# Three norms woven into the products beside them, with the inverse root applied afterwards

## The chip, the cores and the metric

The kernel runs on one core of a Trainium2 chip. The metric is the device time of one execution in microseconds, as the median over runs. The engines are TensorE (PE, with its weight loads PEld), VectorE (DVE), ScalarE (ACT), GpSimd (POOL), and SyncE (SP), which issues DMAs. Each takes its instructions in order and waits on semaphores for the others.

## The reference, cut to what matters

Two transformer blocks for 256 tokens of width 2048, all in float32. The parts around the change are these:

```
h = x + mixed @ w_out                                    # mixed: two recurrent mixers
q = rmsnorm(h, norm_xattn) @ wq                          # 4 heads of 512
s = einsum(q, k) * 512 ** -0.5                           # k, v from the memory tokens
h = h + softmax(s) @ v  (all heads) @ wo
hn = rmsnorm(h, norm_mlp)
h = h + square(relu(hn @ mlp_w_up)) @ mlp_w_down         # width 8192
x2 = rmsnorm(h, norm_final)
y = x2 @ w_in_2                                          # q, k, v, gate of two attentions
out = layernorm(2 ** 0.25 * x2 + attention(y) @ w_out_2)
```

`rmsnorm(x, g)` is `x * rsqrt(mean(x * x) + eps) * g` per token. The inverse root is thus one number per token, and a product is linear in it: it can be applied before the product or to its result. `square(relu(.))` takes it out as its square.

## The kernel before, in words

All matrix products run as three products in a fast float32 format: each operand is split into a head (the rounded value) and a rest (the difference). Weights are streamed in blocks of 512 columns; `block_table` numbers them (`B_OUT` is w_out, `B_Q` the query weights, `B_WO` the cross attention's output weights wo, `B_MLP` the feed-forward weights in four quarters, each of four up and four down blocks, `B_IN2` the second block's input weights, `B_OUT2` its output weights). A block has 8 halves of 256 rows each. Per half, ScalarE copies the weights as heads (`scalar_split`, L641), VectorE subtracts the rests (`vector_split`, L648), and PE does the products: 24 of 128x256 where the result is turned (`flip`, tokens along the columns, L676), 12 of 128x512 where it is not (L679). The splits run four halves ahead (`RING`). Products go to two banks, `ps[0]` and `ps[1]`; whoever empties a bank raises `bank_read`, and the first product of the next block waits for that. `pieces(b)` lists a block's pieces (half, bank, columns) and all engines walk through them as generators, which is how other work is woven in between. In each engine's program the order is fixed by hand; for the last attention it is a string in `ORDER`, one letter for a step of a chain and a number for repeats.

h stands in SBUF with tokens on the partitions. For a product it is needed turned. `scalar_norm` and its counterparts do one norm as a stage of its own, for norms 2, 3 and 4 (xattn, mlp, final):

- ScalarE squares both token tiles with a running sum (`scalar_squares`, L737), GpSimd makes the inverse root (L742, L745), VectorE makes a diagonal of it (`vector_diagonals`, L751). For norm 4, VectorE instead multiplies h by the root and the gain in place (L2321).
- PE turns h in 64 products against the diagonal, or against the identity for norm 4 (`tensor_turn`, L767), in eight pairs of column tiles over six banks.
- ScalarE writes the heads of the turned h into `operand` (`scalar_heads`, L778), VectorE the rests (`vector_rests`, L790 and L792). The next block's first product waits for the last rest (`rests(u)`).

Cross attention: head n's scores, softmax and values (`tensor_cross`, `scalar_cross`, `vector_cross`) are woven into the query block of head n + 1 by `beside`, which spreads the five steps of `XA_STEPS` evenly over the pieces. The last head has no block beside it and runs alone. Its steps: PE's scores (L1745), VectorE's maxima (L1789, L1791), ScalarE's exponentials (L1767), VectorE's division (L1794, L1796), PE's transposes (L1752), a copy (L1772), PE's values (L1758), and a copy into `xo` (L1777). After it all of `xo` is split into heads and rests (L856, L863), and only then the products of wo begin. Before the blocks of w_out, ScalarE's queue issues three DMAs one behind the other: x into `h` (L2214), the stored k (L2217) and v (L2218).

Results of w_out, wo and w_down blocks are added to h by VectorE (`vector_add_to_h`, L724; L726 where h is scaled as well). In the last attention ScalarE keeps q, k and v (L716), and gates take a tanh (L1966) and then VectorE's product (L1989), which releases the bank. A pair of heads: scores on PE (L1845), addition of the bias on VectorE (L1889), maxima, exponentials, division (L1904), transposes (L1852), values (L1860), gating (L1910).

Of the kernel before, what the change touches and what calls it, by code (L numbers as in the profile page):

```python
# [15 lines left out]
P = 128  # L16
D = 2048
T = 256
# [149 lines left out]
def pieces(b):  # L168
# [7 lines left out]
XA_STEPS = ("scores", "maxima", "normalise", "values", "outputs")  # L176
# [41 lines left out]
            "3wa14wa4wawa2wa9wa4wawa2wca9wcwa3wc2wa10wcwa14w"  # L218
        ),
        "tensor": (  # L220
            "82ba6ba2ba2b2a31b2a2b2a7ba2ba2b2a7ba3ba2ba46ba6ba2ba2b2a31b2a2b2a7ba2ba2b2a7ba3ba2ba46bca6bc3bc2b2c5"
            "baba2b2a25bcbc2bc10b2a2ba53bca6bc3bc2b2c5baba2b2a15bc2bc2bc3ba3ba2ba48b"
        ),
        "scalar": (
            "7sksk7sksk7skskasas2a5sksks2as2asasas2asaskask2a7sksk7skskasas2a5sksks2as2asasas2asaskask2a6sk2sk7sk"
            "skcscs2cs2as2a3skskscscs2csasas2asksk7sksk7skskcscs2cs2as2a3sks4kcscscscasasa2sask20s"
        ),
        "vector": (
            "24s3asa6sksk3as2a2s4asa2s4asa2sa15s3asa6sksk3as2a2s4asa2s4asa2sa15s3cscsas3a4sksk2cscs2cs2ascas2a2sa"
            "17s3cscsas3a4sks4k4csacsasasacs2ka3sa3s2k6s2k6s3k2s3ksks3ks9k"  # L230
# [5 lines left out]
def merge(**chains):  # L236

    order = []
    for n, (name, (steps, first, last)) in enumerate(chains.items()):
        for i, step in enumerate(steps):  # L240
            order.append((first + (last - first) * i / len(steps), n, i, name, step))
    return [(name, step) for _, _, _, name, step in sorted(order)]


def beside(b, steps, first):

    n = len(pieces(b))
    return merge(block=(pieces(b), 0.0, 1.0), chain=(steps, first / n, 1.0 - 1.0 / n))
# [11 lines left out]
def walk(order, **chains):  # L260


    for chain in chains.values():
        next(chain)
    times = ""
    for letter in order.replace("\n", "").replace(" ", ""):
        if letter.isdigit():
            times += letter
            continue
        for _ in range(int(times or 1)):  # L270
            next(chains[letter], None)
        times = ""
    for letter, chain in chains.items():
        assert next(chain, "end") == "end", letter

# [72 lines left out]
class Program:  # L348
# [21 lines left out]
    def tiles(self, room):  # L370
# [13 lines left out]
        self.diag = take("diagonals", P, NT, P)  # L384
        self.a_dt = take("a_log_dt_bias", P, 2, GDN_H)
# [29 lines left out]
        self.xk, self.xv, self.xo = take("xa_k_T", P, KT, T), take("xa_v", P, NT, D), take("xa_o_T", P, KT, T)  # L415
        self.qh, self.vh = take("xa_head_q_T", P, XD // P, T), take("xa_head_v", P, NT, XD)
# [3 lines left out]
        room.at = later  # L420
# [3 lines left out]
        room.at = later  # L424
# [75 lines left out]
    def semaphores(self):  # L500
# [30 lines left out]

        self.split_act, self.split_dve = nc.alloc_semaphore("split_heads_made"), nc.alloc_semaphore("split_rests_made")
# [35 lines left out]
        self.x_dve = marks("cross_vector", "v", "max", "neg", "inv", "norm")  # L568
# [3 lines left out]
        self.tanh_made = nc.alloc_semaphore("gate_tanh_made")  # L572
# [76 lines left out]

    def tensor_block(self, b, needs=None):  # L650

        pe, block = self.pe, BLOCKS[b]
        head_x, rest_x = self.hid if block.hidden else self.operand
# [65 lines left out]
    def vector_add_to_h(self, b, scale=None):  # L719
        def keep(g):  # L720
            self.dve.wait_ge(*self.block_made(b, g))
            part = self.h[:, g, BLOCKS[b].col:BLOCKS[b].col + COLS]
            if scale is None:
                i = self.dve.tensor_tensor(part, part, self.ps[g][:, :], ALU.add)  # L724
            else:
                i = self.dve.scalar_tensor_tensor(out=part, in0=part, scalar=scale, in1=self.ps[g][:, :],  # L726
                                                  op0=ALU.mult, op1=ALU.add)
            i.then_inc(self.bank_read[g], 1)
        return keep
# [24 lines left out]
    def tensor_turn(self, u, x, by):  # L754

        self.pe.wait_ge(*self.n_dve.at("scale", u))
        for pair in range(KT // 2):
            bank = self.ps[2 + pair % 6]
            if u == 0 and pair == 5:
# [4 lines left out]
            for c in range(2):  # L764
                for t in range(NT):
                    ct = 2 * pair + c
                    m = self.pe.matmul(bank[:, c * T + t * P:c * T + (t + 1) * P], x[:, t, ct * P:(ct + 1) * P], by(t),  # L767
                                       start=True, stop=True)
            m.then_inc(*self.n_pe.inc(f"t{pair}", u))

    def scalar_heads(self, u, gain, free):
        for pair in range(KT // 2):
            self.act.wait_ge(*self.n_pe.at(f"t{pair}", u))
            if pair == 0 and free:
                self.act.wait_ge(*free)
            for c in range(2):
                ct = 2 * pair + c
                i = self.act.activation(self.operand[0][:, ct, :], self.ps[2 + pair % 6][:, c * T:(c + 1) * T], ACT.Copy,  # L778
                                        scale=1.0 if gain is None else self.pcol(gain, ct))
            i.then_inc(*self.n_act.inc(f"h{pair}", u))  # L780

    def vector_rests(self, u, gain):
        for pair in range(KT // 2):
            self.dve.wait_ge(*self.n_act.at(f"h{pair}", u))
            for c in range(2):
                ct = 2 * pair + c
                src = self.ps[2 + pair % 6][:, c * T:(c + 1) * T]
                out, h = self.operand[1][:, ct, :], self.operand[0][:, ct, :].bitcast(F32)
                if gain is None:
                    i = self.dve.tensor_tensor(out, src, h, ALU.subtract)  # L790
                else:
                    i = self.dve.scalar_tensor_tensor(out=out, in0=src, scalar=self.pcol(gain, ct), in1=h, op0=ALU.mult,  # L792
                                                      op1=ALU.subtract)
            i.then_inc(*self.n_dve.inc(f"r{pair}", u))
# [939 lines left out]
    def tensor_cross(self, n):  # L1734
# [6 lines left out]
        if n:  # L1741
            pe.wait_ge(*A.at("o", n - 1))
# [12 lines left out]
        pe.wait_ge(*A.at("t", n))  # L1755
        for c in range(XD // P):
            for k in range(NT):
                m = pe.matmul((b2, b3)[c // 2][:, (c % 2) * T:(c % 2 + 1) * T], self.vh[:, k, c * P:(c + 1) * P],  # L1758
# [3 lines left out]
    def scalar_cross(self, n):  # L1762
# [3 lines left out]
        for i in range(NT):  # L1766
            a = act.activation(self.e[:, i, :], self.ps[2][:, i * T:(i + 1) * T], ACT.Exp, scale=XD ** -0.5,  # L1767
# [6 lines left out]
        act.wait_ge(*E.at("o", n))  # L1774
        for c in range(2):
            at = n * (XD // P) + 2 * c
            a = act.activation(half_tile(self.xo[:, at:at + 2, :]), self.ps[4 + c][:, :], ACT.Copy)  # L1777
        a.then_inc(*M.inc("o", n))

    def vector_cross(self, n):  # L1780
        dve, M, E, A = self.dve, self.x_dve, self.x_pe, self.x_act
        yield "scores"
        dve.wait_ge(self.kv_in.sem, 32)
        if n:
            dve.wait_ge(*E.at("o", n - 1))
        dve.tensor_copy(self.vh[:, :, :], self.xv[:, :, n * XD:(n + 1) * XD]).then_inc(*M.inc("v", n))
# [4 lines left out]
        dve.tensor_scalar(self.mx[:, :], self.mx[:, :], -XD ** -0.5, None, ALU.mult).then_inc(*M.inc("neg", n))  # L1791
# [5 lines left out]
            .then_inc(*M.inc("norm", n))  # L1797

# [80 lines left out]
    def vector_pair(self, s, n, turn):  # L1879
# [4 lines left out]
        for a in range(2):  # L1884
# [4 lines left out]
            inc(dve.tensor_tensor(x, x, b[a][:, :].rearrange("p (t j) -> p t j", t=NT), ALU.add), f"add{a}")  # L1889
# [17 lines left out]

        for g in range(2):
            dve.wait_ge(self.bank_read[g], self.pair_made(s, n) + 2)
# [20 lines left out]
    def tensor_around(self):  # L1930
        for b in range(B_IN2, B_OUT2):
            yield from self.tensor_block(b, {0: self.n_dve.at("r7", 4)} if b == B_IN2 else None)
        for c in range(4):
            yield from self.tensor_block(B_OUT2 + c, {2 * k: (self.split_dve, 9 + k) for k in range(3)})
        for c in range(4):
            yield from self.tensor_block(B_OUT2 + 4 + c, {0: (self.split_dve, 12)})
# [11 lines left out]
    def scalar_around(self):  # L1948
        act = self.act
        two_rows = lambda x, at: half_tile(x[:, at:at + 2, :])  # L1950
        read = None
        for b in range(B_IN2, B_OUT2):
            part, c = (b - B_IN2) // 8, IN2_ORDER[(b - B_IN2) % 8]
            tiles = self.part[part]
            for g in range(2):
                yield b, g
                if c < 4:
                    self.scalar_keep(b, lambda g: two_rows(tiles["qk"], 4 * c + 2 * g))(g)
                elif c < 6:
                    self.scalar_keep(b, lambda g: tiles["v"][:, g, (c - 4) * COLS:(c - 3) * COLS])(g)  # L1960
# [437 lines left out]
```

## Time and profile before

| what | us |
|---|---|
| median of 3 runs (lowest, highest) | 2543.13 (2541.38, 2543.59) |
| profiled execution, its own time | 2542.27 |
| span of the profiled execution | 2541.0 |
| granted TensorE clock, mean | 0.983 |

The span is the time from the first to the last instruction that the profiler recorded; the profiled execution's own time lies 1.3 us above it. A stage's table gives, for each stretch, an engine's busy time and its number of instructions. PE's busy time counts a product from issue to its modelled end, and products overlap, so rates are read from the distance of their starts. A granted clock of 1.00 is 2.4 GHz, 0.50 is 1.2 GHz.

### The profile page before, as it was taken

What the parts mean: (1) busy time and instruction counts of PE and PEld (TensorE: products, weight loads), DVE (VectorE), ACT (ScalarE), POOL (GpSimd) and SP (SyncE); (2) the same over time, 40 slices, a digit from 0 to 9 for tenths busy, and PEclk for the clock granted to TensorE, in tenths of its full rate; (3) what the DMA queues carried; (4) which work ended last, traced back from release to release, by engine and by line L of the source; (5) the groups of instructions that cost most, each with busy time, mean ns of one, the idle gap of its engine ahead of it and who ended that gap; (6) DMA issues with size and microseconds to landing.
All of it is one profiled execution on the core that took longest, in us unless ns stands there. A gap on an engine that the chain in (4) does not pass through costs nothing.

```text
span 2541.0 us, 42707 instructions
## 1 busy us (share of the span) xinstructions
PE 2414.0 (95%) x18682; PEld 2155.6 (85%) x18682; DVE 1367.8 (54%) x1933; ACT 1076.8 (42%) x1626; POOL 163.9 (6%) x200
## 2 busy tenths in 40 slices
PE   7999999999999898979899999999999899999995
PEld 6999999888887678967897997997997789899874
DVE  5478685566555543334444444444444455656566
ACT  5435444444444334333443443443443344444442
POOL 0011111211211000000010010000000000000001
PEclk9999999999999998989899999999999999999998
DMA  7545354434434753425355555555555455556543
GB/s 231 173 139 191 117 174 127 157 118 129 134 127 137 258 184 100 132 85 191 123 184 184 182 183 184 183 185 183 182 188 183 144 174 181 181 184 175 175 157 125
DMA packets 233334, 415.75 MB, mean 164 GB/s; under 512 B 28409, under 2 KB 49404, under 8 KB 231868
## 3 DMA queue, kind: packets, MB, share of 16 engines
q1 hardware_dynamic: 213708, 385.39, 47.3%
q10 hardware_dynamic: 19440, 27.64, 3.1%
q8 instruction: 147, 2.41, 0.4%
q14 instruction: 39, 0.32, 0.0%
HBM read 402.41 MB, written 18.44 MB: 166 GB/s over the span
## 4 chain that ended last, share of the span: by engine, by line
PE 88%; DVE 5%; ACT 3%; issue 2%; ACTq 0%; SPq 0%; DMA 0%; POOL 0%; DVEq 0%; POOLq 0%
PE bank L676 46%; PE bank L679 28%; ACT weights_head L641 2%; DVE weights_rest L648 2%; PE bank L767 1%; PE bank L1419 1%; PE bank L1429 1%; PE bank L1426 1%; PE bank L1845 1%; DVE h L724 1%; PE bank L1758 1%; PE bank L1860 1%; PE bank L1852 1%; PE bank L1745 1%; PE bank L1128 1%
## 5 line engine op out<-in xcount | busy, mean ns | idle before, releaser
L648 DVE TENSOR_TENSOR weights_rest<-weights_raw,weights_head 128x1024 fp32r<-128x1024 f32 (+1 forms) x696 | 852.1, 1226 | 919.6 <-ACT weights_head L641 917.9
L641 ACT ACTIVATE weights_head<-weights_raw 128x1024 fp32r<-128x1024 f32 (+1 forms) x696 | 734.2, 1056 | 1086.6 <-PE bank L676 576.9
L676 PE MATMUL bank<-operand_head,weights_head 128*128 128x256 f32 x3248 | 952.1, 293 | 14.4 <-issue 5.4
L676 PE MATMUL bank<-operand_rest,weights_head 128*128 128x256 f32 x3248 | 922.0, 284 | 0.0
L676 PE MATMUL bank<-operand_head,weights_rest 128*128 128x256 f32 x3248 | 921.6, 284 | 0.0
L676 PEld LDWEIGHTS bank<-operand_head,weights_head 128*128 128x128 f32 x3248 | 624.6, 192 | 39.4 <-issue 17.9
L676 PEld LDWEIGHTS bank<-operand_rest,weights_head 128*128 128x128 f32 x3248 | 625.4, 193 | 0.6
L676 PEld LDWEIGHTS bank<-operand_head,weights_rest 128*128 128x128 f32 x3248 | 624.6, 192 | 0.0
L679 PE MATMUL bank<-weights_head,operand_head 128*128 128x512 f32 x640 | 259.0, 405 | 25.9 <-issue 11.5
L679 PE MATMUL bank<-weights_rest,operand_head 128*128 128x512 f32 x640 | 252.0, 394 | 0.0
L679 PE MATMUL bank<-weights_head,operand_rest 128*128 128x512 f32 x640 | 251.9, 394 | 0.0
L679 PE MATMUL bank<-weights_head,mlp_hidden_head 128*128 128x512 f32 x512 | 203.1, 397 | 4.3 <-DVE h L724 4.3
L679 PE MATMUL bank<-weights_rest,mlp_hidden_head 128*128 128x512 f32 x512 | 202.3, 395 | 0.0
L679 PE MATMUL bank<-weights_head,mlp_hidden_rest 128*128 128x512 f32 x512 | 202.2, 395 | 0.0
L679 PEld LDWEIGHTS bank<-weights_head,operand_head 128*128 128x128 f32 x640 | 121.5, 190 | 60.8 <-issue 21.1
L679 PEld LDWEIGHTS bank<-weights_head,operand_rest 128*128 128x128 f32 x640 | 121.5, 190 | 26.4
L679 PEld LDWEIGHTS bank<-weights_rest,operand_head 128*128 128x128 f32 x640 | 121.7, 190 | 23.0
L679 PEld LDWEIGHTS bank<-weights_head,mlp_hidden_head 128*128 128x128 f32 x512 | 96.0, 187 | 32.0 <-DVE weights_rest L648 9.2
L679 PEld LDWEIGHTS bank<-weights_head,mlp_hidden_rest 128*128 128x128 f32 x512 | 96.0, 187 | 23.5
L679 PEld LDWEIGHTS bank<-weights_rest,mlp_hidden_head 128*128 128x128 f32 x512 | 96.0, 187 | 22.7
L2361 POOL TENSOR_TENSOR mlp_relu<-mlp_relu 128x512 f32<-128x512 f32 x32 | 35.3, 1103 | 625.2 <-ACT mlp_relu L716 625.2
L1657 DVE TENSOR_TENSOR rw_rkv_tanh_or_inverse<-rw_rkv_tanh_or_inverse,bank 128x512 f32<-128x512 f32 (+1 forms) x40 | 25.4, 634 | 39.4 <-PE bank L1429 39.4
(365 smaller groups left out, 1906.5 us busy)
## 6 DMA issues: line engine op xcount, KB each, us to landing
weights_raw<-in_w_in_dram SPq DMA_DIRECT2D x120, 1024.0 KB, 5.3
weights_raw<-in_mlp_w_up_dram SPq DMA_DIRECT2D x64, 1024.0 KB, 5.2
weights_raw<-in_mlp_w_down_dram SPq DMA_DIRECT2D x64, 1024.0 KB, 5.1
weights_raw<-in_w_out_dram SPq DMA_DIRECT2D x32, 1024.0 KB, 5.1
weights_raw<-in_xattn_wk_dram SPq DMA_DIRECT2D x16, 1024.0 KB, 6.6
weights_raw<-in_xattn_wv_dram SPq DMA_DIRECT2D x16, 1024.0 KB, 5.2
weights_raw<-in_xattn_wq_dram SPq DMA_DIRECT2D x16, 1024.0 KB, 5.1
weights_raw<-in_xattn_wo_dram SPq DMA_DIRECT2D x16, 1024.0 KB, 5.1
```

What stands on the lines that cost most here:

```text
L641: self.act.activation(head, raw, ACT.Copy).then_inc(self.head_made, 1)
L648: self.dve.tensor_tensor(rest, raw, head.bitcast(F32), ALU.subtract).then_inc(self.rest_made, 1)
L676: m = pe.matmul(bank[:, o:o + T], w[:, k, c * P:(c + 1) * P], x[:, kt, :], **kw)
L679: m = pe.matmul(bank[:, :], x[:, kt, g * P:(g + 1) * P], w[:, k, :], **kw)
L724: i = self.dve.tensor_tensor(part, part, self.ps[g][:, :], ALU.add)
L767: m = self.pe.matmul(bank[:, c * T + t * P:c * T + (t + 1) * P], x[:, t, ct * P:(ct + 1) * P], by(t), start=True, stop=True)
L1128: pe.matmul(b2[r, i * C:(i + 1) * C], self.xq[r, 1, i, :], self.yy[r, i, :], start=True, stop=True)
L1419: m = pe.matmul(bx[r, n * C:(n + 1) * C], self.lvr[l % 2][r, n, :], self.xr[r, n, :], start=True, stop=True)
L1426: pe.matmul(by[r, n * C:(n + 1) * C], self.qr[r, n, :], self.yr[r, n, :], start=True, stop=True)
L1429: m = pe.matmul(by[r, (4 + n) * C:(5 + n) * C], self.yr[r, n, :], self.qr[r, n, :], start=True, stop=True)
L1745: m = pe.matmul(b0[:, i * T:(i + 1) * T], self.qh[:, c, i * P:(i + 1) * P], self.xk[:, n * (XD // P) + c, :], start=c == 0, stop=c == XD / ...
L2361: pool.tensor_tensor(r, r, r, ALU.mult).then_inc(self.m_pool, 1)
```

## The change

**Norms 2, 3 and 4** are no longer stages. As soon as a block has finished 512 columns of h, these columns (part c) are squared, turned and split during the next block: squares at half 1 (`scalar_follow_squares`), turn at half 2 (`tensor_follow`, 16 transposes into banks 6 and 7), heads at half 3 (`scalar_follow_heads`), rests at half 4 (`vector_follow_rests`). The last part is turned in the block that reads it, whose halves wait for the parts that they need (`follow_needs`). h is turned without the inverse root. The heads and rests go to a second operand (`self.second`) for `B_Q` and the up blocks, and to `operand` for `B_IN2`. For norm 4 VectorE first multiplies the part by norm_final (`vector_follow_gain`).

**The inverse root** is made from four partial sums (`vector_follow_sum`, `gpsimd_follow`) and is applied later: in the cross attention as the scale of the exponentials and of the maxima; in the feed-forward part as its square, where the down products are added to h; in the last attention to v by ScalarE's keep, to k and the gates by VectorE with the root spread over all partitions (`tensor_wide`, `rstd_wide`), to the query side where the scores are added to the bias (two instructions in place of one), and to h where the first output products are added.

**Cross attention.** The steps stand at pieces given by hand (`CROSS`). The last head is woven into the first block of wo (`LAST_CROSS`), whose halves wait for the head that they read. Outputs are written as heads straight into `operand`, and VectorE subtracts rests per head. The copy of v's columns (`vh`) goes.

**DMAs.** The loads of k and v are issued at the start of w_out's second and third block. norm_final is loaded before the feed-forward part.

The core of the diff (a line of "..." marks what is left out):

```diff
+CROSS = {"tensor": Among(scores=1, normalise=19, values=24), "scalar": Among(maxima=7, normalise=17, outputs=28),
+         "vector": Among(maxima=4, normalise=10, outputs=30)}
+LAST_CROSS = {"tensor": Among(scores=2, normalise=8, values=10), "scalar": Among(maxima=4, normalise=8, outputs=10),
+              "vector": Among(maxima=3, normalise=5, outputs=11)}
+def along(chain, at):
+    at = dict(at)
+    for step in chain:
+        if step[0] in at:
+            yield "along", step[0]
+            at.pop(step[0])()
+        yield step
...
+    def tensor_follow(self, u, c):
+        M, V = self.f_pe[u], self.f_dve[u]
+        if u == 4:
+            self.pe.wait_ge(*V.at(f"g1_{c}"))
+        else:
+            self.part_made(self.pe, u, c)
+        for k in range(2):
+            bank = self.ps[6 + k]
+            if c:
+                self.pe.wait_ge(*V.at(f"r{k}_{c - 1}"))
+            for j in range(2):
+                at = (4 * c + 2 * k + j) * P
+                for t in range(NT):
+                    m = self.pe.transpose(bank[:, j * T + t * P:j * T + (t + 1) * P], self.h[:, t, at:at + P], self.c("ident"))
+            m.then_inc(*M.inc(f"t{k}_{c}"))
+    def vector_follow_gain(self, c):
+        dve, M = self.dve, self.f_dve[4]
+        self.part_made(dve, 4, c)
+        dve.wait_ge(self.gain_in.sem, 16)
+        cols = slice(c * COLS, (c + 1) * COLS)
+        for t in range(NT):
+            dve.wait_ge(*self.f_act[4].at(f"sq{t}_{c}"))
+            dve.tensor_tensor(self.h[:, t, cols], self.h[:, t, cols], self.fin_gain[:, cols], ALU.mult) \
+                .then_inc(*M.inc(f"g{t}_{c}"))
...
 # vector_pair: the scores are added to the bias
-            inc(dve.tensor_tensor(x, x, b[a][:, :].rearrange("p (t j) -> p t j", t=NT), ALU.add), f"add{a}")
+            for i in range(NT):
+                last = dve.scalar_tensor_tensor(out=x[:, i, :], in0=b[a][:, i * T:(i + 1) * T], scalar=self.rstd[:, i:i + 1],
+                                                in1=x[:, i, :], op0=ALU.mult, op1=ALU.add)
+            inc(last, f"add{a}")
...
 # vector_around: k (c in 2, 3) and gates (c in 6, 7)
+                yield b, g, "scale"
+                dve.wait_ge(*self.f_act[4].at("wide"))
+                dve.wait_ge(*self.block_made(b, g))
+                dve.tensor_tensor(to, heads2(self.ps[g][:, :]), bc(self.rstd_wide[:, :].unsqueeze(1), P, 2, T), ALU.mult) \
+                    .then_inc(self.bank_read[g], 1)
...
+    def follow_needs(self, u):
+        return {half: self.f_dve[u].at(f"r{half % 2}_{half // 2}") for half in range(8)}
...
 # tensor_program
+        follow = lambda u, c: {2: lambda: self.tensor_follow(u, c)} if c >= 0 else {}
         for c in range(4):
-            run(self.tensor_block(B_OUT + c, {2 * k: (self.split_dve, k + 1) for k in range(4)}))
-        self.tensor_turn(2, self.h, diag)
-        run(self.tensor_block(B_Q, {0: rests(2)}))
+            run(along(self.tensor_block(B_OUT + c, {2 * k: (self.split_dve, k + 1) for k in range(4)}), follow(2, c - 1)))
+        run(along(self.tensor_block(B_Q, self.follow_needs(2)), follow(2, 3)))
         for n in range(1, XH):
-            weave(beside(B_Q + n, XA_STEPS, 1), block=self.tensor_block(B_Q + n), chain=self.tensor_cross(n - 1))
-        run(self.tensor_cross(XH - 1))
-        for c in range(4):
-            run(self.tensor_block(B_WO + c, {0: (self.split_dve, 8)}))
-        self.tensor_turn(3, self.h, diag)
+            weave(CROSS["tensor"].order(B_Q + n), block=self.tensor_block(B_Q + n), chain=self.tensor_cross(n - 1))
+        rows = {2 * n: self.x_dve.at("rest", n) for n in range(XH)}
+        weave(LAST_CROSS["tensor"].order(B_WO), block=self.tensor_block(B_WO, rows), chain=self.tensor_cross(XH - 1))
+        for c in range(1, 4):
+            run(along(self.tensor_block(B_WO + c), follow(3, c - 1)))
...
 # scalar_program
         for c in range(4):
-            run(self.scalar_block(B_OUT + c))
-        self.scalar_norm(2, "norm_xattn", B_Q)
+            run(along(self.scalar_block(B_OUT + c), {**follow(2, c - 1), **({0: (load_k, load_v)[c - 1]} if c in (1, 2) else {})}))
```

## Rows read from the trace of the kernel before

**Rows 1.** The page's busy line: busy us, share of the span, instructions.
```profile
PE 2414.0 (95%) x18682; PEld 2155.6 (85%) x18682; DVE 1367.8 (54%) x1933; ACT 1076.8 (42%) x1626; POOL 163.9 (6%) x200
```
**Rows 2.** Table of stretches: feed-forward part, first attention stretch.
```profile
core 0: us, PE busy (x) PEld busy (x) DVE busy (x) ACT busy (x) POOL busy (x), PEclk, DMA share, GB/s
...
1233.00:1972.00 739.00, 732.24 (x4608) 656.78 (x4608) 350.92 (x321) 305.54 (x321) 35.30 (x32) 1.00 0.56 181
...
1992.00:2245.00 253.00, 248.92 (x1865) 231.14 (x1866) 133.25 (x168) 113.97 (x174) 0.00 (x0) 1.00 0.55 172
```
**Rows 3.** PE's waits, 952 to 1992 us: us in total, times, longest.
```profile
PE bank L767 <- DVE diagonals L751: 13.3, 2, 6.7
PE bank L1752 <- DVE xa_weights L1796: 11.8, 4, 3.0
PE bank L767 <- DVE h L2321: 10.8, 1, 10.8
PE bank L679 <- issue: 7.0, 1, 7.0
PE bank L679 <- DVE h L724: 5.7, 15, 0.4
PE bank L676 <- issue: 5.4, 3, 1.9
```
**Rows 4.** PE's timeline: first turn, end of queries, start of wo, third turn.
```profile
958.48 10.00 PE L767 MATMUL bank<-diagonals,h 128*128 128x128 f32 x64 [6.66 <-DVE diagonals L751]
...
1101.08 0.28 PE L676 MATMUL bank<-operand_head,weights_rest 128*128 128x256 f32 x1
...
1122.70 0.76 PE L679 MATMUL bank<-weights_head,operand_head 128*128 128x512 f32 x1 [7.03 <-issue]
...
1981.60 8.79 PE L767 MATMUL bank<-constants,h 128*128 128x128 f32 x64 [10.78 <-DVE h L2321]
```
**Rows 5.** Table of stretches: behind the first turn, behind a softmax wait.
```profile
970.00:974.00 4.00, 3.64 (x18) 3.67 (x19) 0.26 (x1) 0.00 (x0) 0.00 (x0) 0.60 0.02 4
...
1046.00:1052.00 6.00, 5.36 (x25) 5.36 (x26) 1.15 (x2) 1.65 (x2) 0.00 (x0) 0.50 0.13 9
```
**Rows 6.** PE's timeline: the attention's transposes and the products behind.
```profile
2098.42 1.04 PE L1852 MATMUL bank<-constants,att_scores 128*128 128x128 f32 x8
2099.21 0.36 PE L676 MATMUL bank<-operand_head,weights_head 128*128 128x256 f32 x1
2099.41 0.28 PE L676 MATMUL bank<-operand_rest,weights_head 128*128 128x256 f32 x1
2099.53 0.28 PE L676 MATMUL bank<-operand_head,weights_rest 128*128 128x256 f32 x1
```
**Rows 7.** The page's split lines; ScalarE's timeline: a square, an exponential.
```profile
L648 DVE TENSOR_TENSOR weights_rest<-weights_raw,weights_head 128x1024 fp32r<-128x1024 f32 (+1 forms) x696 | 852.1, 1226 | 919.6 <-ACT weights_head L641 917.9
L641 ACT ACTIVATE weights_head<-weights_raw 128x1024 fp32r<-128x1024 f32 (+1 forms) x696 | 734.2, 1056 | 1086.6 <-PE bank L676 576.9
...
952.82 1.90 ACT L737 ACTIVATE junk<-h 128x2048 bf16<-128x2048 f32 x1
...
1106.91 0.47 ACT L1767 ACTIVATE xa_weights<-bank,xa_max 128x256 f32<-128x256 f32 x1 [3.97 <-DVE xa_max L1791]
```
**Rows 8.** The chain of waits, a cross head's scores: start, us.
```profile
996.55 3.45 PE bank L1745 x16
```
**Rows 9.** ScalarE's queue and PE's timeline in w_out's first block.
```profile
862.00 8.66 ACTq L2218 DMA_DIRECT2D xa_v<-v_store  x1
...
873.20 0.50 PE L679 MATMUL bank<-weights_head,operand_head 128*128 128x512 f32 x1 [2.74 <-DVE weights_rest L648]
```
**Rows 10.** Attention: VectorE's groups by form, 1992 to 2420; a PE wait.
```profile
L1889 DVE TENSOR_TENSOR att_scores<-att_scores,bank 128x512 f32<-128x512 f32 x22 | 15.0, 684 | 3.2 <-DMA att_scores<-t_store 2.2 <-PE bank L1845 1.0
L1910 DVE SCALAR_TENSOR_TENSOR att_qk_T_a<-bank,att_gate_T_a 128x256 f32<-128x256 f32 x8 | 3.4, 420 | 0.3
...
PE bank L676 <- DVE att_gate_T_a L1989: 2.7, 4, 1.1
```

More of the change, by code:

```diff
@@ L173, in pieces @@
     return [(half, g, c) for half in range(block.halves) for g, c in ends]
-XA_STEPS = ("scores", "maxima", "normalise", "values", "outputs")
+FOLLOW = {2: ("norm_xattn", B_OUT, B_Q), 3: ("norm_mlp", B_WO, B_MLP), 4: (None, B_IN2 - 4, B_IN2)}
 ORDER = {
@@ L233, with __init__, order @@
 }
[L236 to L248, printed above, removed]
+class Among:
+    def __init__(self, **places):
+        self.places = places
+    def order(self, b):
+        out, steps = [], sorted(self.places.items(), key=lambda place: place[1])
+        for n, piece in enumerate(pieces(b)):
+            out += [("chain", step) for step, place in steps if place == n]
+            out.append(("block", piece))
+        return out + [("chain", step) for step, place in steps if place >= len(pieces(b))]
 def weave(order, **chains):
@@ L648, in vector_split, with operand_of @@
         self.dve.tensor_tensor(rest, raw, head.bitcast(F32), ALU.subtract).then_inc(self.rest_made, 1)
+    def operand_of(self, b):
+        if BLOCKS[b].hidden:
+            return self.hid
+        return self.second if B_Q <= b < B_WO or B_MLP <= b < B_IN2 else self.operand
     def tensor_block(self, b, needs=None):
         pe, block = self.pe, BLOCKS[b]
-        head_x, rest_x = self.hid if block.hidden else self.operand
+        head_x, rest_x = self.operand_of(b)
         steps = pieces(b)
@@ L1797, in vector_cross @@
             .then_inc(*M.inc("norm", n))
+        yield "outputs"
+        dve.wait_ge(*A.at("o", n))
+        for c in range(2):
+            at = n * (XD // P) + 2 * c
+            last = dve.tensor_tensor(half_tile(self.operand[1][:, at:at + 2, :]), self.ps[4 + c][:, :],
+                                     half_tile(self.operand[0][:, at:at + 2, :]).bitcast(F32), ALU.subtract)
+        last.then_inc(*M.inc("rest", n))
     def pair_made(self, s, n):
@@ L2229, in scalar_program @@
-        act.wait_ge(*self.block_used(B_WO))
-        act.wait_ge(*self.x_act.at("o", XH - 1))
-        self.scalar_split_rows(self.xo[:, :, :], 0)
-        for c in range(4):
-            run(self.scalar_block(B_WO + c))
-        self.scalar_norm(3, "norm_mlp", B_MLP)
+        weave(LAST_CROSS["scalar"].order(B_WO), chain=self.scalar_cross(XH - 1), block=self.scalar_block(B_WO))
+        for c in range(1, 4):
+            run(along(self.scalar_block(B_WO + c), follow(3, c - 1)))
+        act.wait_ge(*self.x_dve.at("rest", XH - 1))
@@ L2268, in scalar_program @@
                            accum_out=self.ss[:, i:i + 1]).then_inc(*self.l_act.inc(f"sq{i}"))
-    def scalar_norm(self, u, gain, b):
-        for g in range(NT):
-            self.act.wait_ge(self.bank_read[g], b)
-        self.scalar_squares(u, self.h)
-        self.scalar_heads(u, gain, self.block_used(b))
     def vector_program(self):
```

323 lines of the change are left out of this document (215 added, 108 removed).

## The prediction

> **What bounds the kernel now.** I read the page's busy line first: TensorE (PE) is busy 95% of the span, the next engine 54% [rows 1]. Then a table of stages: in the feed-forward stretch PE is idle 7 us of 739, at full clock, and in the first attention stretch 4 of 253 [rows 2]. So nearly all there is to win lies where PE stands still between 952 and 1992 us, and the list of PE's waits there says where [rows 3]. Three kinds belong to the three norms of h (the "turns", L767): 13.3 us for the diagonals (two turns), 10.8 us for the scaled h (the third), and 5.4 us behind the three turns, before the first product ("issue": in the code, the wait for the last rest). 11.8 us are four waits of the cross heads' transposes for their softmax weights (L1752). 7.0 us is PE standing still after the last head, while xo is copied and split. Last I took the places one by one from PE's timeline [rows 4]. The turn itself is PE work that sits on the path as a lump: 10.0, 10.0 (the second reads like the first) and 8.8 us.
>
> A cost that the waits don't show is the clock. Behind these waits the granted clock is at its lower level (1.2 GHz) for a while: 18 matmuls in 3.64 us behind the first turn [rows 5]; the pitch of such matmuls at 2.4 GHz is 0.12 us (the last two starts of rows 6). 18 x 0.12 = 2.2, so 1.5 us are lost. The stretches from 1011, 1083, 1122 and 1233 us repeat this (1.2 to 1.5 lost); the one from 1046 us loses 5.36 - 25 x 0.12 = 2.4 [rows 5].
>
> **Part 1: the three turns go in among the blocks' pieces.** Removed: waits of 13.3 + 10.8 + 5.4 = 29.5 [rows 3], and the lumps, 10.0 + 10.0 + 8.8 = 28.8 [rows 4]: 58.3 us. Behind the first two turns the low clock goes too, 2 x 1.5 = 3.0.
>
> Kept: 64 transposes per norm, now 16 at a time, four times. Eight of the attention's transposes start at 2098.42 and the product behind them at 2099.21 [rows 6]: 0.79 us, 0.10 each; changing back costs 0.1 (0.20 to the next start instead of 0.12). So 64 x 0.10 + 4 x 0.1 = 6.8 per norm, 20.4 in all. The other bound is the turn as it was, 10 per norm and some 10 us more in all. I take 0.10: same operation, in a running stream. Each norm also gets an ordinary block boundary back, where PE waits 0.4 us for the addition to h (15 such waits make 5.7 [rows 3]): 1.2.
>
> Do the parts make new waits? For norms 2 and 3, part c is turned at half 2 of the next block, when its additions are long done: that block's own first products wait for them. ScalarE squares at half 1 and copies four heads at half 3; VectorE makes four rests at half 4. A half lasts 739/256 = 2.9 us (32 blocks of 8 halves) [rows 2]; in it ScalarE's split takes 1.06 and VectorE's 1.23 [rows 7], and weights are split four halves ahead, so a split that is 2 us late makes nobody wait. The last part is asked for by follow_needs at halves 6 and 7 of B_Q, B_MLP or B_IN2: transposes at half 2, heads behind half 2's split, rests behind half 3's, done near the end of half 4. Over a half of room: nothing. The inverse root, some 1.5 us of GpSimd as an estimate (the first wait of rows 4, 6.66, holds it with the squares), is not asked for before the softmax or the first w_down block: nothing; without that cover it would lie on the path.
>
> Norm 4 does make a wait. Its part must be multiplied by norm_final before PE may turn it. Counted from the end of half 0: ScalarE's split 1.1; two squares of 128x512 at 0.67 (between 0.47 for 256 columns and 1.90 for 2048 [rows 7]) and the accumulator's read, to 2.6; VectorE's split ends at 2.35, two multiplications of 0.69 at 3.1 and 3.8. PE comes to half 2 after 2.8 to 2.9. Wait 1.0, in three blocks: 3.0 us (bounds 0, and 3 x (1.0 + 1.5) = 7.5 if each brings the low clock; a wait of 2.74 us in rows 9 brought none, the next products start 0.23 apart). Queued behind it on VectorE is a split with halves of lead. Part 3's turn is two halves behind the block's end: nothing. tensor_wide is 4 small products, 0.5.
>
> Part 1: 58.3 + 3.0 - 20.4 - 1.2 - 3.0 - 0.5 = 36.2 us.
>
> **Part 2: cross heads 0 to 2.** PE's transposes move from piece 13 of 32 to 19, the values from 19 to 24. The chain behind the scores, from the end of half 0: ScalarE's split 1.06, VectorE's 1.23, maxima 0.7 and a column-sized step 0.2, exponentials 1.1, ScalarE's next split 1.06 and VectorE's 1.23 (they stand ahead in order), reciprocal and weights 0.9: 7.5 us. Piece 19 is 15 pieces of 6 x 0.12 behind half 0: 10.8. So the wait goes (three of the four in 11.8: 8.9 [rows 3]), and with it the low clock, 1.5 + 2.4 + 1.2. What is late next: at a block's end ScalarE has a split, two copies of outputs and the keep of bank 0 in line, 1.06 + 3 x 0.67 = 3.1, against 2.9: 0.2 in three blocks. Part 2: 14.0 - 0.6 = 13.4.
>
> **Part 3: the last head among w_out's pieces** (those of the cross attention's wo). From the end of the last query block (1101.08 + 0.28) to the first product of wo (1122.70) are 21.3 us [rows 4]. At full clock PE's own work in it is scores 3.45 [rows 8], values 3.45 (as many products of the same size), four transposes 0.45: 7.35. The copy of xo and its split go; outputs are written straight as heads, rests subtracted once per head. In the new order scores stand before half 1, transposes three halves on (8.6 us; a chain of some 6), values before half 5; from their end two copies of 0.67 and two subtractions of 0.68, 2.7 us, against half 5's 2.8: 0.2 for a wait, 0.3 for changing back. Saved 21.3 - 7.85 = 13.45, and the low clock behind it, 1.5: 14.9.
>
> **Part 4: loads of k and v.** Before, ScalarE issues the copies of h, k and v one behind the other; the third takes 8.66 us, in which it splits nothing, and PE waits 2.74 for a rest [rows 9]. Now k is issued at the start of w_out's second block and v at the third's, 8 halves apart. I take short issues; if 8.66 comes back it meets weights split four halves (11 us) ahead, and costs about 1. Saved 2.7 (bound 1.7).
>
> **Part 5: attention.** Sixteen multiplications by rstd_wide (0.68) come to VectorE, 11 us, and the addition of the scores becomes two of 128x256 at 0.42 instead of one at 0.68 [rows 10]: 0.16 x 32 = 5 us. VectorE is busy 133 of 253 us there [rows 2], so this is hidden but for some boundaries: k's banks are now released behind VectorE's split, some 0.2 later, in 4 blocks. Against that, a gate's bank no longer waits for tanh before it is released; PE waited 2.7 us in 4 places for that in part a [rows 10]. I take 0 (bounds -3, all gate waits gone, and +8, half of VectorE's 16 us seen by PE).
>
> **Sum.** 36.2 + 13.4 + 14.9 + 2.7 + 0 = 67.2. The profiled execution took 2542.3 (its span and 1.3 around it), 0.9 under the median of the runs. 2542.3 - 67.2 = 2475.1, on the median's footing 2476; 1 more for changes of operand that I can't see: **2477**.
>
> **Rivals.**
> 1. *Waits stay in the blocks.* Engines take their instructions in order. If the cross heads' wait remains (13.4 lost), or each of the eight parts of norms 2 and 3 makes PE wait 1.0 to 1.5 as in norm 4: 2485 to 2491. For it: norm 4 does so by my own count. Against it: 3.3 us of slack in the cross blocks, no multiplication ahead of the turn in norms 2 and 3.
> 2. *The transposes run at the low level.* If 16 in a row take 0.2 each and what follows restarts low: 16 x 0.1 + 1.5 = 3.1 us, 12 times, 37 us: 2514. For it: the start of each old turn, whose 64 take 10.0. Against it: eight in a row at 0.10, in a stretch granted 1.00 [rows 2, 6]; sixteen such the trace doesn't show. The Trainium skill ("TensorE: Matmul & The Clock Gate", Part 4: PE-mode transpose) speaks against the change here: it gives about 275 ns for a 128x128 transpose inside a kernel, by which, as an estimate, 192 x 0.175 = 34 us of the saving would go and the time be 2511; the 0.10 of rows 6 disagrees.
> 3. *Slower than before*: the clock stays low behind those 12 groups. It decides from 67/12 = 5.6 us lost per group: 1.6 for the transposes and 8 us of products behind them at half rate. With 10 us behind each: 12 x (1.6 + 5) = 79, so 2556. Against it: the low stretches behind real waits last about 4 to 6 us [rows 5].
>
> **Chances.** Forecast 0.73 (its own range 2470 to 2487, by the bounds of parts 1 and 5); rival 1 0.16; rival 2 0.07; rival 3 0.03; 0.01 that new waits cancel the gain. About 0.2% (5 us) is what a measurement here can tell from no change. Faster 0.96, same 0.01, slower 0.03. The range takes in rival 1, a part of the way to rival 2, and 3 us under the forecast's own range for how runs differ: 2467 to 2500.
>
> **What would show it.** Right: no lumps of transposes between blocks; a granted clock of 1.00 from w_out's second block to the end of the feed-forward stretch; PE's waits without diagonals and xa_weights, and three of about 1 us for norm 4's products with norm_final; transposes at 0.10. Wrong: a clock under 1.00 behind the groups (rivals 2, 3); PE waiting in the cross blocks or at halves 2 of the blocks of norms 2 and 3 (rival 1); a long issue for k or v; an attention stretch (1992 to 2520) longer than 528 us.

## The result, and the profile after

| what | before | after |
|---|---|---|
| median of 4 runs each (lowest to highest), us | 2542.26 (2536.74 to 2543.59) | 2454.64 (2453.44 to 2455.61) |
| profiled execution, its own time, us | 2542.27 | 2453.44 |
| span, us | 2541.0 | 2452.1 |
| granted TensorE clock, mean | 0.983 | 0.994 |

The changed kernel takes 0.9657 of the time before (95% interval 0.9645 to 0.9669), 87 us less. The forecast was 2477, with 2467 to 2500 as the range: the direction was right, the size too small by 22 us, a third of the gain that was forecast.

First the stages, from the start of the first product of each (read from the chain of waits of both kernels):

| from the first product of | before, from | length | after, from | length | gained |
|---|---|---|---|---|---|
| the start of the program | 0 | 857.7 | 0 | 857.4 | 0.3 |
| w_out | 857.7 | 112.6 | 857.4 | 94.2 | 18.4 |
| the query blocks (cross heads) | 970.4 | 152.3 | 951.7 | 114.1 | 38.2 |
| wo | 1122.7 | 110.5 | 1065.8 | 100.1 | 10.4 |
| the feed-forward part | 1233.2 | 758.8 | 1165.9 | 736.8 | 22.1 |
| the second block, to the end of the span | 1992.0 | 549.0 | 1902.7 | 549.5 | -0.4 |

After, PE's waits from 850 to 1950 us, the stretch that holds all three norms and the cross heads (columns as in [rows 3]; the four largest, the other three are 2.8 us in all, none above 0.4):

```profile
PE bank L715 <- DVE h L764: 5.1, 12, 0.4
PE bank L715 <- issue: 4.5, 1, 4.5
PE bank L715 <- DVE h L767: 2.6, 6, 0.4
PE bank L852 <- DVE h L890: 2.6, 3, 0.9
```

Against [rows 3] the diagonals, the softmax weights, the scaled h and both "issue" entries behind a norm or a head are gone; the 4.5 is the split ahead of w_out, which both kernels have. L852 are the new transposes: they wait three times, 0.9 us each, for norm 4's multiplication. The table of stretches of the changed kernel, queries with cross heads, feed-forward part, first attention stretch (columns as in [rows 2]):

```profile
952.00:1066.00 114.00, 113.91 (x885) 110.53 (x884) 48.26 (x56) 47.56 (x69) 1.33 (x4) 1.00 0.47 148
...
1166.00:1903.00 737.00, 727.63 (x4643) 651.72 (x4644) 362.96 (x344) 315.49 (x353) 37.13 (x35) 1.00 0.57 184
1903.00:2155.00 252.00, 248.35 (x1866) 230.95 (x1865) 145.20 (x203) 115.84 (x180) 2.14 (x3) 1.00 0.57 178
```

PE is idle 0.1 us in 114 in the cross heads' stretch, and the granted clock is 1.00 throughout. VectorE does 145 us of work in the attention stretch in place of 133 [rows 2], and PE is idle there for 3.7 us, against 4.1: the added work is hidden.

Where the surplus lies shows in the chain of waits of the changed kernel, one group of transposes inside a w_out block and one quarter of the feed-forward part (start, us, what):

```profile
881.51 5.72 PE bank L715 x24
887.24 0.87 PE bank L852 x8
888.11 13.64 PE bank L715 x60
...
1348.64 90.70 PE bank L712 x768
```

and, in the kernel before, the quarter that answers to it:

```profile
1418.78 92.39 PE bank L676 x768
```

A group takes 0.87 us and has 8 instructions, where I had reckoned 16 in 1.6 (the section on the change says 16 as well; its loops make 8). And the 768 products of four up blocks, the same in number and shape, take 1.7 us less. Neither is a wait that went.

### The profile page after: what moved, and what is told of

It is laid out like the page before. It is cut to its first block, busy times and chain, and to the rows that moved or that the text cites. A ratio compares the mean times of both kernels' runs of the same rounds, so it can differ in the third digit from the quotient of the medians.

```text
span 2452.1 us, 42690 instructions
## 1 busy us (share of the span) xinstructions
PE 2372.6 (97%) x18594; PEld 2117.8 (86%) x18594; DVE 1380.0 (56%) x1988; ACT 1071.3 (44%) x1651; POOL 166.5 (7%) x204
## 4 chain that ended last, share of the span: by engine, by line
PE 90%; DVE 5%; ACT 3%; issue 1%; DMA 0%; SPq 0%; POOL 0%; ACTq 0%; DVEq 0%; POOLq 0%
PE bank L712 46%; PE bank L715 30%; ACT weights_head L672 2%; DVE weights_rest L679 2%; PE bank L1555 1%; PE bank L1565 1%; PE bank L1562 1%; PE bank L2005 1%; PE bank L1997 1%; PE bank L1882 1%; PE bank L1990 1%; PE bank L1264 1%; PE bank L1898 1%; PE bank L1258 1%; PE bank L1538 0%
## 5 line engine op out<-in xcount | busy, mean ns | idle before, releaser
L712 PE MATMUL bank<-operand_head,weights_head 128*128 128x256 f32 x1968 | 583.8, 297 | 5.1 <-DVE weights_rest L679 2.7
L712 PE MATMUL bank<-operand_rest,weights_head 128*128 128x256 f32 x1968 | 556.1, 283 | 0.0
L712 PE MATMUL bank<-operand_head,weights_rest 128*128 128x256 f32 x1968 | 555.7, 282 | 0.0
L712 PEld LDWEIGHTS bank<-operand_head,weights_head 128*128 128x128 f32 x1968 | 375.8, 191 | 27.6 <-issue 12.1
L712 PEld LDWEIGHTS bank<-operand_rest,weights_head 128*128 128x128 f32 x1968 | 376.4, 191 | 0.4
L712 PEld LDWEIGHTS bank<-operand_head,weights_rest 128*128 128x128 f32 x1968 | 376.0, 191 | 0.0
L712 PE MATMUL bank<-second_operand_head,weights_head 128*128 128x256 f32 x1280 | 360.9, 282 | 2.1 <-DVE h L764 1.3
L712 PE MATMUL bank<-second_operand_rest,weights_head 128*128 128x256 f32 x1280 | 358.0, 280 | 0.0
L712 PE MATMUL bank<-second_operand_head,weights_rest 128*128 128x256 f32 x1280 | 356.4, 278 | 0.0
L712 PEld LDWEIGHTS bank<-second_operand_rest,weights_head 128*128 128x128 f32 x1280 | 240.6, 188 | 0.2
```

Of the source, the lines that this page charges most:

```text
L712: m = pe.matmul(bank[:, o:o + T], w[:, k, c * P:(c + 1) * P], x[:, kt, :], **kw)
```

## The experiments

All are edits of the changed kernel unless it is said otherwise. Times are given as the ratio to the kernel before, run on the same chip beside them; 0.001 of it is 2.5 us, and the changed kernel's own is 0.9657, from its own runs, not repeated beside these.

**Products in place of transposes.**

```diff
-                    m = self.pe.transpose(bank[...], self.h[:, t, at:at + P], self.c("ident"))
+                    m = self.pe.matmul(bank[...], self.h[:, t, at:at + P], self.c("ident"), start=True, stop=True)
```

> The changed kernel with plain products against the identity in tensor_follow in place of transposes, in the same 12 places. Theory A (a float32 product stands in the trace as two records, a transpose as one, so a norm is 32 transposes and not 64, and the sum counted each group twice): a group shows 16 records and takes about 1.8 us in place of 0.87, the kernel 10 to 11 us more than the changed one, some 2465. Rival (the count was right and the missing 10 us lie elsewhere): a group keeps 0.9 us, no change.

Measured: 2468.02 us, ratio 0.9702 (0.9687 to 0.9716), some 11 us more than the changed kernel. Its chain of waits:

```profile
912.18 1.79 PE bank L852 x16
```

The same 8 products are 16 records of 0.11 us. Theory A holds: in this trace a plain float32 product is two records, a transpose one (a product in the fast format is one too: 768 in four up blocks, as many as the code makes). The Trainium skill ("Perfetto Trace Analysis", Optimizing Tensor Performance: Transposes) asks for transposes rather than a standard matmul; this run agrees, with 1.79 against 0.87 us per group.

**The operand's place in SBUF.** Five runs. In the kernel before, the operand lies 128 bytes behind a multiple of 256, as the weights' tiles do in every run. The second operand of the changed kernel lies 160 behind a multiple, the hidden tiles (the squared results of the up blocks, stationary in the w_down blocks) 160 too (96 before). A product's stationary operand is the one that PE's weight load takes, the moving one is the other.

First the kernel before with its operand moved:

```diff
+        room.at += 32
         self.operand = take("operand_head", P, KT, T, dt=F32R), take("operand_rest", P, KT, T, dt=F32R)
+        room.at += 96
```

> The kernel before with the operand's two tiles moved by 32 bytes and 96 bytes of gap behind them, so that the other tiles keep their place modulo 128 bytes. Theory B (what made the up blocks faster in the changed kernel, 0.1181 us from product to product in place of 0.1203, is the place of the second operand in SBUF, 32 bytes behind a multiple of 128, where the first lies on a multiple): in the up blocks 768 products take 90.7 in place of 92.4 us. Whether products that read the operand as their stationary side change too is open: w_out's 84 products take 19.3 us now, w_down's, whose operand lies 96 bytes behind a multiple, 19.85. If they don't, about 21 us less in all (9744 products x 0.0022); if they do, about 12 of it come back. Rival (the place doesn't matter, the traffic around the products does): 92.4 stays, no change.

Measured: 2526.39 us, ratio 0.9937 (0.9918 to 0.9956), 16 us less than the kernel before, from places of tiles alone, and between the two sums written down (21 and 9). Its chain of waits, a w_out block and an up quarter:

```profile
880.35 19.85 PE bank L681 x84
...
1409.83 89.84 PE bank L678 x768
```

In the kernel before these were 92.39 (the row in the section on the result) and 19.33:

```profile
884.81 19.33 PE bank L679 x84
```

Of the four up quarters two take 89.84 and two 90.70. So the place acts on both kinds of product, in opposite directions: products with the operand as the moving side become faster, those with it as the stationary side slower. Theory B holds, and the rival falls. The edit also moves every tile behind the operand by 128 bytes, which keeps their place modulo 128 but not modulo 256: the hidden tiles go from 96 to 224, and their 84 products from 19.85 to 19.93 us. The products compared above read none of these tiles.

Then the changed kernel with the second operand on a multiple of 128 (here also of 256):

```diff
+        room.at = (room.at + 127) // 128 * 128
         self.second = take("second_operand_head", P, KT, T, dt=F32R), take("second_operand_rest", P, KT, T, dt=F32R)
+        room.at += 32
         behind = room.at
```

> The changed kernel with the second operand moved to a multiple of 128 bytes, all tiles behind it kept as they are modulo 128. Theory B: 768 products of an up quarter take 92.4 in place of 90.7 us, five such sets of four blocks (queries and four quarters) 8.5 us more, some 2463. Rival (not the place): no change.

Measured: 2463.11 us, ratio 0.9683 (0.9668 to 0.9697), some 7 us more than the changed kernel by the ratios. The profile bears out only part of it as the place's doing:

```profile
1353.46 91.37 PE bank L714 x768
```

That is 0.7 us more in this quarter, not 1.7. The two stages that read the second operand, queries and feed-forward, last 115.4 and 740.4 us, against 114.1 and 736.8: 4.9 more. The hidden tiles move along, to 32 behind a multiple of 256, and their 84 products stay at 19.85 to 19.87. The rest of its longer span lies ahead of w_out (2.0 us) and in the second block (2.4), which the edit doesn't touch, so it belongs to the run. The edit put the tile on a multiple of 256, and the old operand lies 128 behind one; the two places aren't the same to the pace, and 91.4 lies between 90.7 and 92.4.

The hidden tiles, stationary in the w_down blocks, were moved to a multiple of 256:

```diff
+        room.at = (room.at + 127) // 128 * 128
         self.relu = [take(f"mlp_relu{g}", P, 2, T) for g in range(2)]
```

> The changed kernel with the feed-forward part's tiles (relu, hidden heads and rests) moved to a multiple of 128 bytes. If the place of the stationary operand sets the pace of the w_down blocks (84 products in 19.85 us, against 19.33 in w_out's, whose operand lies on a multiple): 16 blocks x 0.6, 9 to 10 us less, some 2445. If only the moving side's place matters: no change, since the hidden tiles are the stationary side.

Measured: 2454.8 us, ratio 0.9649 (0.9633 to 0.9665), no difference. A w_down block's 84 products take 19.77 us, against 19.85. Next they were moved to 128 behind a multiple of 256, where the weights lie:

```diff
+        room.at = (room.at + 127) // 256 * 256 + 128
```

> The changed kernel with the feed-forward tiles moved so that they lie 128 bytes behind a multiple of 256, as the operand and the weights do. Theory C (products of w_out run at 0.2275 us because their stationary operand lies as the weights do modulo 256; the run that moved the operand brought them to 0.233, the run that moved the hidden tiles to a multiple of 256 left 0.2325): the 1536 products of w_down go from 0.2333 to 0.2275, 8 to 9 us less, some 2446. Rival (not that place): no change.

Measured: 2445.71 us, ratio 0.9618 (0.9604 to 0.9631), 9.9 us less than the changed kernel. A w_down block of this run, and one of the changed kernel:

```profile
1280.64 19.34 PE bank L716 x84
```
```profile
1302.52 19.85 PE bank L715 x84
```

19.34 in place of 19.85, in 16 blocks of 96 products. Theory C holds for this place.

Last the operand by 64 bytes in the changed kernel (`room.at += 64` ahead of it, 192 behind):

> The changed kernel with the operand moved by 64 bytes (256 with the gap). If any place off the weights' own 128 bytes serves as the 32 did: 0.117 between products with turned result in place of 0.120, 0.233 with plain result, 7 us less in all, some 2447. If only an odd multiple of 32 bytes does: no change in either.

Measured: 2453.74 us, ratio 0.9648 (0.9635 to 0.9661). Both paces change as with 32 bytes (the chain's 60 products of a w_out block take 14.02 in place of 13.64), but the sum is 2 us, where I had written 7, and lies within the interval: with plain results slower and turned results faster, they nearly cancel in this kernel.

**Cross heads 0 to 2 at the old pieces.**

```diff
-CROSS = {"tensor": Among(scores=1, normalise=19, values=24), "scalar": Among(maxima=7, normalise=17, outputs=28),
-         "vector": Among(maxima=4, normalise=10, outputs=30)}
+CROSS = {"tensor": Among(scores=1, normalise=13, values=19), "scalar": Among(maxima=7, normalise=13, outputs=25),
+         "vector": Among(maxima=7, normalise=13, outputs=25)}
```

> The changed kernel with the steps of cross heads 0 to 2 back at the pieces that the even spreading gave them (transposes at 13, values at 19 of 32), all else as changed. Theory (the wait is a matter of places: the chain takes 7.5 us behind half 0, piece 13 stands 6.5 behind it): three waits come back with the low clock behind them, up to 13.4 us more, some 2468; if VectorE's shorter queue (no copy of v) lets the wait shrink to about 1 us without a low clock, 3 us more. Rival (the wait went because v's copy went): no change.

Measured: 2468.52 us, ratio 0.9705 (0.9688 to 0.9721), 12 us more than the changed kernel. PE's waits:

```profile
PE bank L1889 <- DVE xa_weights L1934: 7.7, 3, 2.6
```

Three waits of 2.6, and a granted clock below 1.00 behind them again (0.89 and 0.87 in stretches of 4 us behind the first two). The places bring this gain, not the copy of v that went.

**Loads together before w_out.**

```diff
+        load_k()
+        load_v()
         for c in range(4):
-            run(along(self.scalar_block(B_OUT + c), {**follow(2, c - 1), **({0: (load_k, load_v)[c - 1]} if c in (1, 2) else {})}))
+            run(along(self.scalar_block(B_OUT + c), follow(2, c - 1)))
```

> The changed kernel with the loads of k and v issued one behind the other before the first w_out block, as before. Theory: the third issue takes 8 to 9 us again and PE waits 2.7 us for a rest; 2.7 more, some 2457. Rival (the wait had another cause): no change and no long issue.

Measured: 2459.97 us, ratio 0.968 (0.966 to 0.97), 6 us more. The profiled execution is the longest of its four (2467.25), so its waits are at the upper end. ScalarE's queue and timeline, and PE's waits:

```profile
865.61 7.38 ACTq L2413 DMA_DIRECT2D xa_v<-v_store  x1
...
888.64 2.00 ACT L672 ACTIVATE weights_head<-weights_raw 128x1024 fp32r<-128x1024 f32 x2 [6.26 <-DMA weights_raw<-in_w_out_dram]
```
```profile
PE bank L715 <- DVE h L767: 7.2, 6, 5.0
...
PE bank L715 <- DVE weights_rest L679: 0.3, 1, 0.3
```

The long issue is back (v lands 23.7 us after it, 10.1 in the changed kernel), but the wait it was to bring, PE on a rest, is 0.3. What costs in this execution is later: w_out's weights come 6.3 us late while the 4 MB of k and v are on their way, the split in front of the addition to h waits for them, and PE for the addition, 5.0 us. The kernel before has the same long issue and no such wait, and the other three executions were 7 to 9 us shorter than this one, so where they lose time isn't shown. Price and place were both other than I had written. That the loads one behind the other cost something is likely and not certain: the interval overlaps the changed kernel's.

**The last head alone before wo.**

```diff
-        weave(LAST_CROSS["tensor"].order(B_WO), block=self.tensor_block(B_WO, rows), chain=self.tensor_cross(XH - 1))
+        run(self.tensor_cross(XH - 1))
+        run(self.tensor_block(B_WO, rows))
```

(the same on ScalarE and VectorE)

> The changed kernel with the last cross head run alone before the first wo block, outputs still written as heads and rests subtracted per head. Forecast's view (weaving brings the 14.9 us): that much more. Rival (most of it came from writing heads straight and from halves that wait only for the head that they read): only the waits inside the head come back, 0.9 + 3.0 + 0.7 and a low clock of 1.5, about 6 us more, some 2461.

Measured: 2464.6 us, ratio 0.9694 (0.9676 to 0.9712), 9.4 us more: between the two. PE's waits, and the table of a stretch behind them:

```profile
PE bank L1889 <- DVE xa_weights L1934: 3.1, 1, 3.1
...
PE bank L1882 <- ACT xa_head_q_T L752: 0.9, 1, 0.9
...
PE bank L1898 <- ACT xa_weights_T L1912: 0.7, 1, 0.7
```
```profile
1078.00:1082.00 4.00, 3.72 (x9) 3.00 (x10) 0.00 (x0) 0.23 (x1) 0.00 (x0) 0.50 0.00 0
```

The waits inside the head are 4.7 us, and its values run at 1.2 GHz behind them. Of the 14.9 us of part 3 about 9 are weaving's. What does not come back is the 7.0 us of standing still behind the last head [rows 3]: the values run from 1078.28 us for 6.08 us, and wo's first product starts at 1084.36. Outputs that are written as heads at once and halves that wait only for their own head took that away together; no run tells the two apart.

**Norm 3 as a lump, the root still applied behind.** The four calls of tensor_follow, of squares with heads, and of rests stand behind the last wo block in place of inside the next ones:

```diff
+        for c in range(4):
+            self.tensor_follow(3, c)
```

> The changed kernel with norm 3's four parts squared, turned and split one behind the other between the last wo block and the first up block, the root still applied behind the products. If the deferred root is what brings the saving: PE waits only for additions and banks, 3 us more. If the weaving brings it: the parts' chain of transposes, heads and rests over two banks stands on the path, each part some 2 us, 7 to 10 us more with a low clock, some 2463.

Measured: 2462.33 us, ratio 0.9682 (0.9667 to 0.9698), 6.4 us more. PE's waits and the stretch behind them:

```profile
PE bank L852 <- DVE second_operand_rest L905: 5.6, 3, 3.2
```
```profile
1168.00:1172.00 4.00, 2.01 (x9) 1.67 (x10) 2.64 (x7) 3.75 (x11) 0.00 (x0) 0.51 0.00 0
```

So weaving is worth about 6 us to norm 3; the intervals just touch, but the waits of 5.6 and the low clock are in the trace. A norm between stages cost 18.6 us before, with a block boundary of 0.4 in it. What is left of the gain comes without weaving. Transposes for products are 0.9 us a group of it, by the first run; how much the later root gives by itself no run shows.

**Norm 4 one half later** (`3 if u == 4 else 2` in the key of tensor_follow, heads at half 4, rests at 5).

> The changed kernel with norm 4's parts turned at half 3 of the next block, heads at half 4, rests at half 5, one half later than as changed. Theory (PE's three waits of 0.9 for the multiplication by norm_final are the whole price of that place): the waits go, 2.6 less, some 2452. Rival (the wait moves to the rests or to a bank): no change.

Measured: 2451.32 us, ratio 0.9642 (0.9629 to 0.9656). In its list of PE's waits the entry for norm_final is gone and no other has come. The time is 3.3 us under the changed kernel's median; the intervals overlap, so only the wait's going is certain.

**All places together**: the operand moved by 32 bytes, the hidden tiles where the weights lie, norm 4 one half later.

> The changed kernel with three edits together: the operand moved by 32 bytes (256 in all with the gap behind it), the feed-forward tiles 128 bytes behind a multiple of 256, norm 4 turned one half later. If each holds by itself: products of the mixers and of the last attention's input blocks 5952 x 0.003 = 18 less, those that read the operand as stationary 1920 x 0.0055 = 10.6 more, hidden tiles 8.5 less, later turn 2.6 less: 18 less in all, some 2436. With the place of the hidden tiles without effect: some 2445.

Measured: 2439.65 us, ratio 0.9592 (0.9577 to 0.9606), 16.5 us less than the changed kernel by the ratios and the fastest of all runs. The interval lies wholly under the changed kernel's.

## Why the prediction was wrong, step by step

- **Part 1, "64 transposes per norm"** is the step that failed. I took 64 from the rows of the old turn [rows 4], which are float32 products, and 0.10 us from rows of transposes [rows 6]. One product is two records there: the old turn's loops make 32 products, not the 64 that I gave them in words. So a norm has 32 transposes: 12 groups of 0.87 are 10.4 us, where I kept 20.4. 10.0 us of the 22. That 0.10 was nearly the right price for one transpose is borne out (0.11).
- **No step spoke of the second operand's place.** The sum puts the products that stay the same at nothing, without a reason; its 1 us for changes of operand goes the other way. Five sets of four flipped blocks (queries, four quarters) by 92.39 - 90.70 are 8.4 us, an estimate from one quarter. That a place sets this pace is shown by moving a tile in both kernels: off the old place in the kernel before, 92.39 became 90.70 or 89.84; onto a multiple of 256 in the changed one, 4.9 us of the 8.4 came back. The second operand 128 behind a multiple, as the old one lies, was not tried.
- **Part 1, waits and lumps**: 58.3 us went, and the low clock behind two turns. Norm 4's three waits were sized 1.0 and are 0.9; no other part makes a wait. Right.
- **Part 2**: 13.4 forecast; undone by itself it costs 12.2. Right, and nothing is late at the blocks' ends, where I had given 0.6.
- **Part 3**: the last head and wo gained as written, to within 1.2 us a stage, once the transposes and the pace are put right; but weaving is two thirds of that (9.4 of 14.9, by undoing it); the rest came with how the outputs are written and waited for.
- **Part 4**: 2.7 was the wait that the trace showed. In the changed kernel no wait for a rest is left in w_out. Undone, it costs about 6 us by the ratios, with intervals that overlap, and not by that wait (0.3). So the size is not confirmed and the mechanism is not the one that I wrote.
- **Part 5**: 0 forecast; the stage grew by 0.4, and it holds about 1.8 us of new work on PE (one group, and 0.9 for the spread of the root, where I had 0.5). Right.
- **Rival 1** fell: in the blocks of norms 2 and 3 and of the cross heads only the waits of 0.4 for additions to h are left. **Rivals 2 and 3** fell: 8 transposes in 0.87 us, 0.11 each, and 1.00 granted in every stretch of the table. Their own price was doubled as well, by the count of 16. The Trainium skill ("TensorE: Matmul & The Clock Gate", Part 4: PE-mode transpose) gives about 275 ns for a 128x128 transpose, measured in bf16. The changed kernel's trace agrees with that as the length of one float32 transpose (270 to 330 ns, median 272). But they overlap and start 0.11 us apart, so I was wrong to set that length against the 0.10 of [rows 6], which is a distance of starts.

By stages the two mended terms leave 3.3 us unexplained (88.9 gained in the span; 67.2 + 10.0 + 8.4), spread over the queries, wo and the attention with 1.2 at most in one. I have no run for them.

## What to carry to other kernels

Before a count from a trace is multiplied by a duration from another row, count the same operation in the code: records are not operations, and here the two rows were of different kinds. A stall between stages holds three things, the wait, the work that stands as a lump and the slower clock behind it, and moving work in among the products gives back the wait and the slower clock. The work itself stays on TensorE: here 10.4 of the lumps' 28.8 us, and it is that small because transposes took the place of products. When a change gives an operand a new tile, the pace of products that look unchanged belongs among the unknowns.

## What the runs showed of the hardware that I had not expected

The place of a tile in SBUF changes the pace of TensorE at full clock by 1 to 3%. With the operand as the moving side (256 columns), 768 products take 92.4 us when it lies as the weights do modulo 256 bytes, 91.4 on a multiple of 256, 90.7 or 89.8 at 160 behind a multiple. Both values occur between quarters of one run, and without any tile moved: all quarters of the changed kernel behind the first take 90.7, while two of the run with the last head alone take 89.84. So the place is not all that sets the pace, and this 0.9 us a quarter has no cause here. With the activations as the stationary side and 512 columns of weights moving it is the other way round: 84 products take 19.3 us where both lie alike, 19.85 (19.8 to 19.9) at the other places tried, 0, 32, 96, 160 and 224 behind a multiple. Which part of the address counts, and why the two sides differ in sign, these runs don't tell: only a few places were tried, all at multiples of 32 bytes, and the weights' tiles were never moved, so lying alike and lying at 128 are the same here.
